# Softmax masks carried in the padding rows of transposed keys and queries, with a new order of emission

### Which function is being tuned?

```python
# per block of 128 queries: 256 keys (previous block, current block), 8 heads in 2 key groups, head dim 64
scores = einsum('bnqkgd,bnskd->bnkgqs', qg, kb) * HEAD_DIM ** -0.5
dist = q_idx[:, :, None] - key_idx[:, None, :]
allowed = (dist >= 0) & (dist <= WINDOW) & (key_idx[:, None, :] >= WINDOW - n_prefix_valid)
scores = where(allowed, scores, -inf)
p = exp(scores - m); denom = p.sum() + exp(sink - m)
out = einsum('bnkgqs,bnskd->bnqkgd', p / denom, vb)
```

### Which lines change?

The transposed keys get four variants side by side, and the 64 rows that were zero in each are filled once, at the start, with mask rows: for a query at position t of a half tile, row t holds -30000 for each key that it may not see. The queries of each group get their own tile, whose other 64 rows hold an identity, once for each half of the 128 queries. The score product is then two matmuls of 4 x 64 queries, each with the key variant of its half, over all 128 rows. The masking matmul stays only for the score blocks of mask kind 2 (the first tile of the second part, two blocks). The key copy on ScalarE writes four variants, the query copy is in two halves. LAG, FRONTS and PACE get other values, the rates move to a table with a slightly lower last one, and the scratch for dynamic DMA is given as 8192.

```diff
-LAG = 9
+LAG = 10
-FRONTS = {'KE': 1, 'H2S': 1, 'OTA': 1, 'SC': 1, 'SU': 0, 'OO': 1, 'AT': 1, ...}
-PACE = {..., 'KP4': 0.71, 'SPV': 1.61, 'KLN': 1.74, 'KU': 0.87, ...}
+FRONTS = {'KE': 1, 'H2S': 2, 'OTA': 1, 'SC': 1, 'SU': 0, 'OO': 0, 'AT': 1, ...}
+PACE = {..., 'KP4': 0.74, 'SPV': 1.36, 'KLN': 1.87, 'KU': 0.72, ..., 'OW': 1.01, 'MERGE': 0.73, ...}
+RATE = {'T0': 0.585, 'T1': 0.638, 'T3': 0.688, 'T3L': 0.45, 'K': 1.009, 'S': 1.769, 'F': 2.061}
-    rate_part = {0: 0.585, 1: 0.638, 3: 0.688, 4: 0.462}
-    rate_k, rate_s, rate_f = 1.009, 1.769, 2.061
-    nc = bass.Bass("TRN2", target_bir_lowering=False)
+    nc = bass.Bass("TRN2", target_bir_lowering=False, dynamic_dma_scratch_size=8192)
-        negm = sb("negm", [128, 3, 128], BF16)
+        negp = sb("negp", [128, 1], BF16)
-        qT = [sb("qT%d" % i, [128, 4, 128], BF16) for i in range(2)]
-        kT = [[sb("kT%d_%d" % (i, g), [128, 128], BF16) for g in range(2)] for i in range(3)]
+        qT = [[sb("qT%d_%d" % (i, g), [128, 4, 128], BF16) for g in range(2)] for i in range(2)]
+        kT = [[sb("kT%d_%d" % (i, g), [128, 4, 128], BF16) for g in range(2)] for i in range(3)]
# TensorE, SC
-                    e.matmul(BB[psi][:], lhsT=kT[kp][g][:], rhs=qT[t['par']][:], start=True, stop=False)
-                    e.matmul(BB[psi][:], lhsT=identb[:], rhs=bc(negm[:, s['mk'], :], 1, [128, 4, 128]), start=False, stop=True).then_inc(...)
+                    en.wait_ge(mrow_rdy, 'z')
+                    sc4 = BB[psi][:].rearrange("p (j t) -> p j t", j=4)
+                    var = 0 if kp == t['kv'] else 2
+                    for half in range(2):
+                        q0 = half * 64
+                        ins = e.matmul(sc4[:, :, q0:q0 + 64], lhsT=kT[kp][g][:, var + half, :], rhs=qT[t['par']][g][:, :, q0:q0 + 64], start=True, stop=(s['mk'] != 2), skip_group_check=True)
+                    if s['mk'] == 2:
+                        ins = e.matmul(BB[psi][:], lhsT=identb[:], rhs=negp[:].broadcast_to([128, 512]), start=False, stop=True, skip_group_check=True)
+                    ins.then_inc(...)
# ScalarE, QT
-                    e.activation(out=qT[t['par']][:].rearrange("p j t -> p (j t)"), in_=bfv(FB[s['fb'] % 2])[:, 0:512], func=AF.Copy).then_inc(...)
+                    q0, q1 = [qT[t['par']][g][64 * g:64 * g + 64].rearrange("p j t -> p (j t)") for g in range(2)]
+                    own(e.activation(out=q0, in_=bfv(FB[s['fb'] % 2])[0:64, 0:512], func=AF.Copy))
+                    e.activation(out=q1, in_=bfv(FB[s['fb'] % 2])[64:128, 0:512], func=AF.Copy).then_inc(...)
# ScalarE, KT
-                    own(e.activation(out=kT[t['kv']][0][0:64, :], in_=bfv(FB[s['fb'] % 2])[0:64, 0:128], func=AF.Copy))
-                    e.activation(out=kT[t['kv']][1][64:128, :], in_=bfv(FB[s['fb'] % 2])[64:128, 0:128], func=AF.Copy).then_inc(...)
+                    own(e.activation(out=kT[t['kv']][0][0:64], in_=bc(bfv(FB[s['fb'] % 2])[0:64, 0:128], 1, [64, 4, 128]), func=AF.Copy))
+                    e.activation(out=kT[t['kv']][1][64:128], in_=bc(bfv(FB[s['fb'] % 2])[64:128, 0:128], 1, [64, 4, 128]), func=AF.Copy).then_inc(...)
# VectorE, once at the start
+                    for i in range(3):
+                        own(e.tensor_copy(out=kT[i][0][64:128], in_=pT[0][64:128]))
+                        own(e.tensor_copy(out=kT[i][1][0:64], in_=pT[0][0:64]))
+                    ...
+                            ins = e.tensor_copy(out=qT[i][g][r0:r0 + 64].rearrange("p j (h t) -> p (j h) t", h=2), in_=bc(identb[r0:r0 + 64, r0:r0 + 64], 1, [64, 8, 64]))
```

More of the change, by code:

```diff
@@ L30 @@
 LEAD = 3
-FRONTS = {'KE': 1, 'H2S': 1, 'OTA': 1, 'SC': 1, 'SU': 0, 'OO': 1, 'AT': 1, 'OTH': 1, 'QE': 0, 'PV': 0, 'OW': 1}
-PACE = {'P5': 1.4, 'P0': 1.09, 'NONE': 0.37, 'KP4': 0.71, 'SJ3': 0.85, 'SPV': 1.61, 'OO': 0.6, 'KLN': 1.74, 'KT': 1.15, 'SQK': 0.76, 'AT': 1.12, 'SJ1': 1.01, 'P3': 1.02, 'BG': 0.73, 'P1': 1.07, 'KM': 0.53, 'P2': 1.04, 'SEND': 1.39, 'KP3': 1.64, 'SA': 0.21, 'KSTATS': 0.43, 'H2S': 0.95, 'OTA': 1.17, 'KU': 0.87, 'CUM': 0.91}
+FRONTS = {'KE': 1, 'H2S': 2, 'OTA': 1, 'SC': 1, 'SU': 0, 'OO': 0, 'AT': 1, 'OTH': 1, 'QE': 0, 'PV': 0, 'OW': 1}
+PACE = {'P5': 1.4, 'P0': 1.09, 'NONE': 0.37, 'KP4': 0.74, 'SJ3': 0.85, 'SPV': 1.36, 'OO': 0.6, 'KLN': 1.87, 'KT': 1.15, 'SQK': 0.76, 'AT': 1.12, 'SJ1': 1.01, 'P3': 1.02, 'BG': 0.73, 'P1': 1.07, 'KM': 0.53, 'P2': 1.04, 'SEND': 1.39, 'KP3': 1.64, 'SA': 0.21, 'KSTATS': 0.43, 'H2S': 0.95, 'OTA': 1.17, 'KU': 0.72, 'CUM': 0.91, 'HT': 1.0, 'P4': 1.0, 'QT': 1.0, 'QE': 1.0, 'KE': 1.0, 'SU': 1.0, 'SC': 1.0, 'PV': 1.0, 'OTH': 1.0, 'OW': 1.01, 'H2T': 1.0, 'STATS': 1.0, 'SF': 1.0, 'SJ2': 1.0, 'MERGE': 0.73, 'KP1': 1.0}
+RATE = {'T0': 0.585, 'T1': 0.638, 'T3': 0.688, 'T3L': 0.45, 'K': 1.009, 'S': 1.769, 'F': 2.061}
 XEARLY = 5
@@ L466, in mixer @@
             t = tiles[k]
-            rate[0] = rate_k if t['kind'] == 'K' else rate_s if t['smp'] else rate_part[4 if t['part'] == 3 and t['i'] > 5 else t['part']]
+            rate[0] = RATE['K' if t['kind'] == 'K' else 'S' if t['smp'] else 'T3L' if t['part'] == 3 and t['i'] > 5 else 'T%d' % t['part']]
             nx = tiles[k + 1] if k + 1 < n else None
@@ L493, in mixer @@
                 add('MERGE', tiles[k])
-                rate[0] = rate_f
+                rate[0] = RATE['F']
                 yield from Fg(k)
@@ L499, in mixer @@
             if alone and not t['smp']:
-                rate[0] = rate_s
+                rate[0] = RATE['S']
             if k + 1 < n:
@@ L762, in build_program @@
     c_sins = din("c_sins", [128, 8])
-    c_negm = din("c_negm", [128, 3, 128])
+    c_negp = din("c_negp", [128, 1])
+    c_mrow = din("c_mrow", [128, 4, 128])
     c_mrel = din("c_mrel", [2, 128, 128])
@@ L889, in build_program @@
         act_own, dve_own, pool_own = sig('act_own'), sig('dve_own'), sig('pool_own')
-        pinit, bbz, lbs, es_done = sig('pinit'), sig('bbz'), sig('lbs'), sig('es_done')
+        pinit, bbz, lbs, es_done, mrow_rdy = sig('pinit'), sig('bbz'), sig('lbs'), sig('es_done'), sig('mrow_rdy')
         stat, nrs, e1_rdy, fg_rdy, logf, ecl, encl, rso_rdy = (sig(n) for n in ('stat', 'nrs', 'e1_rdy', 'fg_rdy', 'logf', 'ecl', 'encl', 'rso_rdy'))
@@ L1076, in pe_program @@
                     en.wait_ge(bb_done[psi], s['u'] - 1)
-                    e.matmul(BB[psi][:], lhsT=kT[kp][g][:], rhs=qT[t['par']][:], start=True, stop=False)
-                    e.matmul(BB[psi][:], lhsT=identb[:], rhs=bc(negm[:, s['mk'], :], 1, [128, 4, 128]), start=False, stop=True).then_inc(bb_full.h, bb_full.up((psi, s['u'])))
+                    en.wait_ge(mrow_rdy, 'z')
[6 more added lines that the diff above has]
+                        ins = e.matmul(BB[psi][:], lhsT=identb[:], rhs=negp[:].broadcast_to([128, 512]), start=False, stop=True, skip_group_check=True)
+                    ins.then_inc(bb_full.h, bb_full.up((psi, s['u'])))
                 elif kd_ == 'PV':
@@ L1136, in pe_program @@
                         en.wait_ge(fb_done[fb % 2], fb - 2)
-                        e.matmul(FB[fb % 2][:, 0:16], lhsT=kcT[q_][64 * g:64 * g + 64, :], rhs=qT[t['par']][64 * g:64 * g + 64, :, j:64:16], start=True, stop=True).then_inc(fb_full.h, fb_full.up(fb))
+                        e.matmul(FB[fb % 2][:, 0:16], lhsT=kcT[q_][64 * g:64 * g + 64, :], rhs=qT[t['par']][g][64 * g:64 * g + 64, :, j:64:16], start=True, stop=True).then_inc(fb_full.h, fb_full.up(fb))
                 elif kd_ == 'SJ3':
@@ L1162, in pe_program @@
                         en.wait_ge(fb_done[fb % 2], fb - 2)
-                        e.matmul(FB[fb % 2][:], lhsT=kT[t['kv']][g][:], rhs=qT[t['par']][:], start=True, stop=True).then_inc(fb_full.h, fb_full.up(fb))
+                        r0 = 64 * g
+                        e.matmul(FB[fb % 2][:], lhsT=kT[t['kv']][g][r0:r0 + 64, 0, :], rhs=qT[t['par']][g][r0:r0 + 64], start=True, stop=True).then_inc(fb_full.h, fb_full.up(fb))
                 elif kd_ == 'SPV':
@@ L1304, in act_program @@
                     en.wait_ge(fb_full, s['fb'])
-                    e.activation(out=qT[t['par']][:].rearrange("p j t -> p (j t)"), in_=bfv(FB[s['fb'] % 2])[:, 0:512], func=AF.Copy).then_inc(fb_done[s['fb'] % 2].h, fb_done[s['fb'] % 2].up())
+                    q0, q1 = [qT[t['par']][g][64 * g:64 * g + 64].rearrange("p j t -> p (j t)") for g in range(2)]
+                    own(e.activation(out=q0, in_=bfv(FB[s['fb'] % 2])[0:64, 0:512], func=AF.Copy))
+                    e.activation(out=q1, in_=bfv(FB[s['fb'] % 2])[64:128, 0:512], func=AF.Copy).then_inc(fb_done[s['fb'] % 2].h, fb_done[s['fb'] % 2].up())
                 elif kd_ == 'P4':
@@ L1338, in act_program @@
                     en.wait_ge(pinit, 'z')
-                    own(e.activation(out=kT[t['kv']][0][0:64, :], in_=bfv(FB[s['fb'] % 2])[0:64, 0:128], func=AF.Copy))
-                    e.activation(out=kT[t['kv']][1][64:128, :], in_=bfv(FB[s['fb'] % 2])[64:128, 0:128], func=AF.Copy).then_inc(fb_done[s['fb'] % 2].h, fb_done[s['fb'] % 2].up())
```

(30 more changed lines are left out.)

### Where does the old version spend its time?

One profiled execution on the slowest core, in us unless ns is written; L12 is line 12 of the kernel. 1 busy time (PEld: TensorE's weight loads), 2 busy tenths in 40 slices (PEclk: granted clock), 3 DMA queues, 4 the chain that ended last, 5 costly groups with the idle time before them and its releaser, 6 DMA issues.

```text
span 2786.1 us, 53590 instructions; the slowest of 8 cores (2745.4 to 2786.1 us)
## 1 busy us (share of the span) xinstructions
PE 2514.8 (90%) x16249; PEld 1431.7 (51%) x16249; DVE 1515.4 (54%) x3176; ACT 1332.4 (48%) x3322; POOL 811.3 (29%) x1284
## 2 busy tenths in 40 slices
PE   3758999999999999998999999989898779999898
PEld 1435666655555455554555555545554445555454
DVE  0424555655655576655456564545465445567556
ACT  2535555555556433554454534454356555543312
POOL 2423222333333201433333312222344554420000
PEclk7879999999999999999789999999999899999999
DMA  9957456577567976699447662253225322245622
GB/s 163 150 108 173 170 146 184 164 175 185 145 133 146 227 229 205 149 204 168 133 121 180 176 236 79 99 179 136 93 96 177 121 84 76 59 121 164 200 99 95
DMA packets 178963, 414.14 MB, mean 149 GB/s; under 512 B 73136, under 2 KB 109152, under 8 KB 164448
## 3 DMA queue, kind: packets, MB, share of 16 engines
q1 hardware_dynamic: 159408, 334.44, 36.7%
q0 software_dynamic: 19280, 76.29, 19.8%
HBM read 405.04 MB, written 143.65 MB: 197 GB/s over the span
## 4 chain that ended last, share of the span: by engine, by line
PE 66%; DMA 10%; ACT 9%; issue 6%; DVE 5%; POOL 3%; SPq 0%; ACTq 0%; DVEq 0%; POOLq 0%
PE MB L1197 17%; PE MB L1205 17%; PE FB L977 14%; PE BB L1110 5%; DMA wu<-w_ub 2%; DMA x<-xacc 1%; DMA w_in_sb<-w_in 1%; PE FB L998 1%; DMA hp<-hst 1%; PE BB L982 1%; PE FB L1022 1%; POOL ft L1834 1%; PE FB L1024 1%; PE MB L1007 1%; ACT uT L1450 1%
## 5 line engine op out<-in xcount | busy, mean ns | idle before, releaser
L1197 PE MATMUL MB<-hTm,wu 128*128 128x384 bf16 (+4 forms) x4608 | 716.0, 301 | 49.8 <-DMA hTm<-hp 33.3
L1205 PE MATMUL MB<-wd,uT 128*128 128x512 bf16 (+1 forms) x2880 | 736.9, 386 | 21.6 <-DVE xacc L1689 10.5
L1689 DVE SCALAR_TENSOR_TENSOR xacc<-MB,r2t,xacc 128x512 f32<-128x512 f32 (+1 forms) x720 | 531.6, 745 | 155.8 <-PE MB L1205 144.7
L977 PE MATMUL FB<-w_in_sb,hT 128*128 128x512 bf16 (+1 forms) x2504 | 578.3, 376 | 41.7 <-DMA w_in_sb<-w_in 32.0
L1682 DVE TENSOR_TENSOR uT<-uT 128x384 bf16<-128x384 bf16 (+4 forms) x576 | 261.8, 456 | 602.4 <-ACT uT L1450 599.7
L1197 PEld LDWEIGHTS MB<-hTm,wu 128*128 128x128 bf16 x4608 | 426.1, 99 | 280.3 <-issue 75.4
L1450 ACT ACTIVATE uT<-MB 128x384 bf16<-128x384 f32 (+4 forms) x576 | 244.9, 427 | 521.8 <-PE MB L1197 519.9
L1205 PEld LDWEIGHTS MB<-wd,uT 128*128 128x128 bf16 (+1 forms) x2880 | 269.9, 100 | 292.7 <-issue 61.1
L977 PEld LDWEIGHTS FB<-w_in_sb,hT 128*128 128x128 bf16 x2504 | 246.4, 100 | 300.5 <-issue 91.4
L1230 ACT ACTIVATE ft<-FB,sstat 128x512 f32<-128x512 f32 x135 | 92.7, 687 | 247.0 <-PE FB L977 246.4
L1110 PE MATMUL BB<-w_o_sb,tq 128*128 128x512 bf16 x720 | 175.5, 389 | 6.2 <-ACT tq L1375 6.0
(11 more groups left out here) (210 smaller groups left out, 3457.1 us busy)
## 6 DMA issues: line engine op xcount, KB each, us to landing
wu<-w_ub SPq DMA_DIRECT2D x136, 512.0 KB, 4.7
wd<-w_db SPq DMA_DIRECT2D x68, 1024.0 KB, 5.8
X<-x SPq DMA_DIRECT2D x53, 512.0 KB, 5.0
xp<-X SPq DMA_DIRECT2D x45, 512.0 KB, 3.3
xacc<-xp SPq DMA_DIRECT2D x43, 512.0 KB, 5.7
w_ub<-w_up POOLq DMA_DIRECT2D x40, 512.0 KB, 11.4
w_db<-w_dn POOLq DMA_DIRECT2D x20, 1024.0 KB, 18.2
x<-xacc SPq DMA_DIRECT2D x32, 512.0 KB, 5.0
```

The costliest lines, as they stand in the source:

```text
L977: ins = e.matmul(FB[fb % 2][:, 0:c1 - c0], lhsT=hT[:, kc, :], rhs=w_in_sb[gi][:, kc, :], start=(kc == 0), stop=(kc == 7))
L1197: ins = e.matmul(MB[m % 3][:, 0:ntok], lhsT=wu[:, kc, f0:f0 + 128], rhs=hTm[:, kc, s['c0']:s['c0'] + ntok], start=(kc == 0), stop=(kc == 7))
L1205: ins = e.matmul(MB[m % 3][0:np_, :], lhsT=uT[s['ui']][:, fc, s['off']:s['off'] + np_], rhs=wd[:, fc, half * 512:(half + 1) * 512], start= ...
L1689: e.scalar_tensor_tensor(out=xh, in0=MB[m % 3][0:np_, :], scalar=r2t[0:np_, t['g']:t['g'] + 1], in1=xh, op0=ALU.mult, op1=ALU.add).then_in ...
```

### How fast was the old version?

| what | before |
|---|---|
| median of 3 runs | 2885.19 us (2766.13, 2885.19, 2930.47) |
| profiled execution: span of the slowest core | 2786.1 us (all cores 2745.4 to 2786.1) |
| TensorE matmul busy | 2514.8 us, 90% |
| VectorE busy | 1515.4 us, 54% |
| ScalarE busy | 1332.4 us, 48% |
| GpSimd busy | 811.3 us, 29% |
| mean granted TensorE clock, die 0 and die 1 | 0.966 and 0.960 |
| chain that ended last | PE 66%, DMA 10%, ACT 9%, issue 6%, DVE 5% |

### What happened to the run time?

Run time went up by 0.70%.

| | before | after |
|---|---|---|
| runs: median (lowest to highest) | 2907.83 us (2766.13 to 3026.56), 6 runs | 2791.72 us (2784.41 to 2919.29), 6 runs |
| ratio, 95% interval | 1 | 1.0070 (1.0050 to 1.0089) |
| profiled run | span 2786.1 us | 2784.41 us, span 2783.1 us |
| TensorE busy, slowest core | 2514.8 us | 2474.9 us |
| TensorE busy, mean of the six cores whose matmul records are complete | 2490.2 us | 2465.8 us |

Some executions of either kernel are disturbed and run some per cent long; they make the median of before, and the ratio leaves them out. By the ratio the change costs 0.7%, 19 us of some 2775. The waits are the rows of the view of waits summed for each core.

A forecast was written before the change was run, and what follows sets the result against it. The prediction took TensorE, busy 90%, to bound the kernel. Its terms, -36 + 3 + 11 - 5 = -27 us, from the lowest time before, 2766, gave 2739 us; it predicted 2740 us, range 2695 to 2840.

The forecast's parts named there:

- nearly one for one: TensorE, busy 90% of the span: what shortens its queue shortens the end by nearly as much.
- almost no idle time before the score matmuls: TensorE's queue: the score matmuls sit back to back, which was taken as a sign that TensorE bounds the kernel.
- The pitch of 0.217 us for a masking matmul: TensorE's queue: each 512-column masking matmul costs (1.03 - 0.379) / 3 = 0.217 us, so removing 168 saves 36 us.
- Two halves of 256 columns: Score product on TensorE: two matmuls with a weight load each cost 0 to 5 us extra, entered as 3.
- a fifth of the 57 us of new ScalarE work: Longer key and query copies on ScalarE: 57 us more work, of which 11 us was put on the path.
- the new order is a gain of 5 us: Order of emission: a gain of 5 us with a wide error, since waits of TensorE are few.
- The rival that the forecast named: Longer bank holds and later MLP groups open waits in most of 45 tiles: about 2835 us; slower given 0.10.

### Why was the prediction wrong: idle time took the place of the removed matmuls?

Two things together made the forecast gain a loss. Taking the masking matmuls off TensorE brought next to nothing, because TensorE then waited about as much longer. And the main cause of the measured 0.7% is one line of the new order, FRONTS, which says how many steps of the next tile's front follow each step of the tile's back. The new values take one from behind the recurrence's output and add one behind the residual sum, so each front step in between comes one place later, and less TensorE work stands between the last value product of a tile and the transposes of its normalised attention heads. With that line alone put back, the changed kernel took 0.9989 (0.9968 to 1.0009) of the time before, in place of 1.0070 (1.0050 to 1.0089); with it kept and LAG, PACE and rates put back, 1.0041 (1.0017 to 1.0065).

That the line costs the time is shown; by which waits is open in part. TensorE's wait for the normalisation ahead of those transposes is 46.3 us in the changed kernel on core 2, 3.3 in the one before, 9.2 with the line put back. But with the line put back the softmax waits stand one step earlier, ahead of the value products, and their sum is larger, not smaller. What the line itself opens is a wait of 8.6 us for VectorE to take the recurrence's output out of its bank (0.2 before, 0.1 with the line put back) and 5 us more for the key copy; the rest is spread, and TensorE is also 7 us longer busy with the same matmuls, at a mean clock of 0.9605 in place of 0.9629. The whole balance against the kernel before, in us, from one profiled execution of each (busy time from the six cores with complete records, the rest from all eight):

| what was changed | TensorE busy | all its waits | for exponentials and normalisation | for the recurrence's output | for the key copy | mean span of a core |
|---|---|---|---|---|---|---|
| the whole change | -24 | +36 | +13 | +8 | +10 | +11 |
| the whole change, FRONTS put back | -32 | +29 | +21 | 0 | +5 | -5 |
| the whole change, all of the order put back | -28 | +32 | +16 | 0 | +5 | +1 |
| only the masking matmuls left out | -35 | +35 | +12 | 0 | 0 | -3 |
| only the longer ScalarE copies | +1 | +17 | +7 | 0 | +5 | +14 |
| only the new order | +9 | +24 | +8 | +6 | +4 | +30 |

Point by point:

- That what shortens TensorE's queue shortens the end "nearly one for one": this step failed. It was read from a busy share of 90%. Leaving all masking matmuls out of the kernel before, which is 37 us of queue, gave 0.9961 (0.9918 to 1.0004), 11 us. TensorE's waits grew by 35 us in the mean of the 8 cores, 12 of them in the waits for the softmax's exponentials and normalisation, which come behind the score products, 14 in one late load of an input tile, and the rest spread. That there is almost no idle time before the score matmuls was true, 2.4 us in all on the slowest core, and the wrong place to look: part of the idle time is behind them. The Trainium skill, Perfetto Trace Analysis, Identifying the Most-Contended Engine, says to optimise the engine with the highest occupancy first, and that matmul busy share is no good measure of how near TensorE is to its roofline. Here the engine with the highest share gave back 11 us for 37 us of work taken from it.
- The pitch of 0.217 us for a masking matmul, 36 us for 168: right as a measure of the queue. Two halves of 256 columns cost no more queue than one of 512: the next matmul starts 0.22 us after the pair (610.64 to 610.86 below), as after one whole (in the kernel before, a score product, its masking matmul and the next matmul start at 609.39, 609.60 and 609.82). The Trainium skill, TensorE: Matmul & The Clock Gate, "Wait — 56ns, not 53.3ns?", gives 215.7 ns from start to start for 512 columns at the higher clock, and the trace agrees with 217. TensorE's busy time fell by less, 24 us in the mean, at a slightly lower mean clock (0.9605, from 0.9630).

```profile
610.64 0.38 PE L1082 MATMUL BB<-qT,kT 128*128 128x256 bf16 x2
610.86 1.46 PE L1205 MATMUL MB<-hTm,wu 128*128 128x384 bf16 x8
```

- That a fifth of the 57 us of new ScalarE work reaches TensorE, 11 us: near. With the copies alone ScalarE was 56 us busier and the kernel took 1.0051 (1.0023 to 1.0079), 14 us, some of which may be a slow weight load at its start. The fifth was a guess that came out. This alone is about what the removal gave, 11 us.
- That the new order is a gain of 5 us, since waits are few: this step failed too, in sign and size. The order alone, in the kernel before, took 1.0102 (1.0079 to 1.0124), 28 us more. Waits were few, 260 us of 2762, because the old list had TensorE work under the paths through ScalarE and VectorE; a new list is priced by what it leaves under them, and the prediction did not follow the two changed entries of FRONTS to the steps that they move.

The three parts measured alone sum to -11 + 14 + 28 = 31 us, the whole change to 19; the intervals of the parts are wide enough to allow this difference, so no overlap of the parts is shown. With all of the order put back, the changed kernel ran in 2771.34 us in its one run that can be compared, against a median of 2773.3 for the kernel before: the folded masks are worth about nothing, and the order is what made the change a loss. The sum forecast was -27 us, taken from the lowest time of 2766, some 9 us under the median of comparable runs. That the measured time lies inside the forecast range is owed to its top, set for the spread of the runs, and not to the mechanism. The rival that the forecast named, a new wait in most tiles, was the right kind, but it put that wait at the two banks of the fronts and laid it to copies and LAG. The bank wait did grow, from 5.5 to 16.7 us on core 2; the larger one is at the mixed heads.

### What carries over to other kernels?

Before taking work from the busiest engine, look at what follows it: if it soon waits for another engine's answer to its own result, the work removed was cover. Here the waits grew by 35 us for 37 us of work removed, though not all at the first wait behind it. Price a change of order by the paths, not by the engines' shares: for each round trip through another engine's list, add up the work that the list puts beneath it, and count what stands ahead in that engine's list, for here a square of the MLP, itself waiting for ScalarE, held the softmax's normalisation by 3 us. Add up all waits, too, before a large row is called the loss: with FRONTS put back, 37 us less in one row came back as 45 us in two others. And test the two halves of a combined change apart, since one can hide that the other brings nothing.

### What was not expected of the hardware?

A short wait can cost more than its length. After the wait of 2.47 us in the changed kernel (core 2), and a next one of 2.82 us for the MLP's input, the granted clock of two stretches of 7 us is 0.77 and 0.76 of full, a mix of the two levels of 2.4 and 1.2 GHz, where the stretch ahead has 1.00 (the columns after the ten of busy time are clock, DMA share and GB/s):

```profile
612.00:619.65 7.65, 5.18 (x39) 2.94 (x38) 2.32 (x6) 5.30 (x10) 2.30 (x2) 1.00 0.68 79
619.65:627.00 7.35, 4.66 (x16) 2.73 (x16) 1.83 (x4) 2.57 (x5) 3.33 (x4) 0.77 0.83 160
627.00:634.00 7.00, 6.86 (x32) 3.76 (x33) 1.27 (x3) 1.84 (x5) 0.00 (x0) 0.76 0.92 287
```

The kernel before shows the same behind a wait of 2.40 us ahead of a value product: 0.78 in the 7.7 us after it. One output projection half of eight matmuls took 2.88 us in the slow stretch and 1.89 outside. Over the whole run the mean clock of the 8 cores is 0.9605 in after and 0.9630 in before; 0.0025 of 2,770 us is an estimate of 7 us for the lower clock. That the new waits cause it is not shown: with only the longer copies TensorE waited 17 us more, and the mean clock was 0.9646.

The other surprise is ScalarE's copy: its time follows the columns and not the partitions (64x128 272 ns, 64x512 592, 128x512 594), so splitting one copy into two halves by partition doubled it.
